# Attention on VectorE: the low half of a pair behind the next pair's third scores, the third copy of transposed probabilities ahead of the queries

## The chip, the cores and the metric

The kernel runs on one core of a Trainium2 chip. The metric is the device time of one execution in microseconds (us), the median of several runs. The work is laid out on five engines that run side by side and meet only at semaphores: TensorE (PE; its weight loads are listed as PEld), VectorE (DVE), ScalarE (ACT), GpSimd (POOL) and SyncE (SP), which issues the transfers.

## The reference

The program is a two-layer encoder on 16 meta tokens and 512 frames, width 1024: an S5 state-space mixer and a gated FFN with a short convolution in the first layer; windowed attention with sinks and the same FFN in the second. Only the attention concerns us:

```python
def sink_attend(q, k, v, bias, sink):
    s = jnp.einsum('bnqkgd,bnskd->bnkgqs', q.astype(f32), k.astype(f32)) * (HEAD_DIM ** -0.5)
    s = s + bias[None]
    sk = sink[None, None, :, :, None, None]
    m = jnp.maximum(jnp.max(s, axis=-1, keepdims=True), sk)
    p = jnp.exp(s - m)
    p = p / (jnp.sum(p, axis=-1, keepdims=True) + jnp.exp(sk - m))
    o = jnp.einsum('bnkgqs,bnskd->bnqkgd', p, v.astype(f32))
...
    return jnp.concatenate([o_meta, o_real], axis=1) @ w_o
```

There are 16 heads, 4 key/value heads, chunks of 64 frames; each chunk sees 16 meta tokens, its own chunk and the one before (144 keys).

## The kernel before

Every dense product is made of three, since each float32 operand is split in a high and a low half: hi*hi, hi*lo and lo*hi. ScalarE makes the high half of a weight tile (`w_hi`), GpSimd the low half (`w_lo`). One *slab* (L1151 to L1172) is a product over 8 such tiles: 6 matmuls a tile, 48 in all.

The attention works through 8 pairs of heads, `hp` = 0 to 7. Pairs 0, 1, 6 and 7 are written out, pairs 2 to 5 run in a loop of two pairs a turn. On TensorE (L1304 to L1357) one pair is, in this order:

1. scores, in three groups t = 0, 1, 2 of three chunks, one PSUM bank each (L1308, 9 matmuls, one row `L1308 ... x18` or `x9` in the views);
2. seven of the eight tiles of the *next* pair's query slab (L1313). The last pair has no next one; in its place stand seven tiles of the first output slab (L1319), which multiplies `ao_hi` and `ao_lo` of pairs 0 to 6 by `w_o`, and waits ahead of its first matmul for the low half of pair 6 (L1318);
3. transposes of the probabilities of groups 0 and 1 (L1324, L1325), then the eighth tile of the query slab, then the transposes of group 2;
4. the products with the values, groups 0, 1, 2 (L1337, L1338). Each waits for the copies of its transposed probabilities (L1330). Ahead of product 2 stands also the wait for the next pair's queries, `q_evicted` (L1353).

TensorE takes matmuls in this order only. VectorE does for each pair: for each group add the ALiBi bias to the scores, take the maximum and the stabiliser (`scores(t)`, L1730 to L1733); add and invert the denominators (`denominators(t)`, L1739, L1740) once ScalarE has done the group's exponentials (L943, L944); copy the transposed probabilities to SBUF (`pt`, `ptm`: L1755, L1756); scale the next pair's queries out of PSUM (`q_out`: L1718, L1721 twice); and subtract the high half of the attention output from the product (`ao_lo`: L1759, L1760), for which ScalarE must first have copied that high half (`ao_hi`: L950, L951), which it does when product 2 is done. Between denominators and transposes GpSimd multiplies the probabilities by the inverse (L1990, L1991).

VectorE also takes its instructions in the order written. Each `dve.wait_ge` below blocks all that is written behind it.

Of the kernel before, what the change touches and what calls it, by code (L numbers as in the profile page):

```python
# [31 lines left out]
ALU = mybir.AluOpType  # L32
# [5 lines left out]
META = 16  # L38
L = SEQ + META
# [25 lines left out]
HP = HEADS // 2  # L65
# [13 lines left out]
GRP = 3  # L79
# [21 lines left out]
class Chain:  # L101
# [22 lines left out]
    def link(self, ins):  # L124

        self.did(ins)
        self.sync()
# [11 lines left out]
def trunk(nc, x, meta, s5_norm, s5_lambda_re, s5_lambda_im, s5_log_step, s5_b_re, s5_b_im, s5_c_re, s5_c_im,  # L139
# [64 lines left out]
    f32 = lambda ap: ap.bitcast(F32)  # L204

    def tile_of(t, m, a=0, b=L):

        return t[:, m, a:b] if isinstance(m, int) else t[:, bass.ds(m, 1), a:b].rearrange("p a n -> p (a n)")

    def column(t, m):  # L210
        return t[:, m:m + 1] if isinstance(m, int) else t[:, bass.ds(m, 1)]
# [101 lines left out]
    ao_hi = tiles(zb.put("ao_hi", KD * L, F32R), KD)  # L313
    ao_lo = tiles(zb.put("ao_lo", KD * L, F32R), KD)
# [22 lines left out]
    with ctx:  # L337
        sem = lambda name: ctx.enter_context(nc.semaphore(name))

        slot = [ctx.enter_context(nc.psum_tensor(f"slot{n}", [P, 2, 512], F32)) for n in range(4)]  # L340
# [57 lines left out]
        pt_full, pt_copied, pv_done, ao_hi_done, ao_lo_done = (  # L398
            sem(n) for n in ("pt_full", "pt_copied", "pv_done", "ao_hi_done", "ao_lo_done"))
# [1020 lines left out]
        def _(dve):  # L1420
            chain = Chain(dve, dve_chain)
            tt, ts, stt = nc.vector.tensor_tensor, nc.vector.tensor_scalar, nc.vector.scalar_tensor_tensor
# [184 lines left out]
            def update(p, m, e, g, last_slab):  # L1607

                dve.wait_ge(slab_used, last_slab)
                first, product = {"dn0": (0, acc_of), "o": (LIVE, live_of), "dn1": (META, real_of)}[p]  # L1610
                hm = halves(tile_of(h, m, first))
                tt(hm, product(e), hm, ALU.add).then_inc(h_done[p], 1)  # L1612
                if g is not None:
                    dve.wait_ge(x_hi_done[p], m + 1)
                    stt(tile_of(xa_lo, m), tile_of(h, m), column(gain(g), m), f32(tile_of(xa_hi, m)),
                        ALU.mult, ALU.subtract).then_inc(x_lo_done[p], 1)

            def inverse_rms(p, scaled=False):
                dve.wait_ge(stat_read[p], 1)
                nc.vector.reciprocal(rinv[:, :], rinv[:, :]).then_inc(rinv_ready[p], 1)  # L1620
                dve.wait_ge(rinv_ready[p], 1)
                if scaled:
                    ts(rinv8[:, :], rinv[:, :], HD ** -0.5, None, ALU.mult).then_inc(rinv_ready[p], 1)

            def loop_2(n, body):

                body(0, 0)
                body(1, 1)
                k0 = chain.k
                with dve.Fori(1, n // 2) as i:  # L1630
                    for e in range(2):
                        body(dve.snap(i * 2 + e), e)
                assert chain.k == k0, "the chain does not count here"
# [63 lines left out]
            def attention():  # L1697
                inverse_rms("dn0", scaled=True)
                dve.wait_ge(rinv_ready["dn0"], 2)
                for q in range(4):  # L1700
                    dve.wait_ge(slab_used, S_KV + 2 * q + 2)
                    tt(halves(kvt[:, q, :]), acc_of(q), halves(rinv[:, :]), ALU.mult).then_inc(kv_evicted, 1)
                    for k in range(2 * q, 2 * q + 2):
                        dve.wait_ge(xq_hi_done, k + 1)
                        stt(xq_lo[:, k, :], h[:, k, :], gain(G_ATT)[:, k:k + 1], f32(xq_hi[:, k, :]),
                            ALU.mult, ALU.subtract).then_inc(xq_lo_done, 1)
                dve.wait_ge(dist_set, 1)
                bank = [slot[1][:, 0, :], slot[1][:, 1, :], slot[2][:, 0, :]]

                def q_out(hp, e):  # L1710

                    dve.wait_ge(slab_used, hp * 2 + (S_Q + 2))
                    if not isinstance(hp, int) or hp >= 2:
                        dve.wait_ge(scores_done, (hp - 1) * GRP)
                    for x in range(2):
                        part = slice(x * HD, (x + 1) * HD)

                        tt(qt[part, e, 0:NCH, x, :].rearrange("p (a n) f -> p a n f", a=2),  # L1718
                           slot[0][part, :, Q_LEAD:Q_LEAD + SEQ // 2].rearrange("p a (n f) -> p a n f", f=CH),
                           rinv8[part, META:L].rearrange("p (a n f) -> p a n f", a=2, f=CH), ALU.mult)  # L1720
                        ins = tt(qt[part, e, NCH, x, LIVE:META], slot[0][part, 0, 0:Q_LEAD], rinv8[part, LIVE:META], ALU.mult)  # L1721
                    ins.then_inc(q_evicted, 1)

                def heads(hp, e, ahead):
                    def scores(t):

                        three = slice(GRP * t, GRP * (t + 1))
                        dve.wait_ge(scores_done, hp * GRP + (t + 1))
                        s = prob[:, e, three, :]
                        link(stt(s, dist[:, three, :], column(negslope, hp),  # L1730
                                 bank[t][:, 0:GRP * KEYS].rearrange("p (n j) -> p n j", n=GRP), ALU.mult, ALU.add))
                        link(nc.vector.reduce_max(mneg[:, e, three], s, AX.X))  # L1732
                        ts(mneg[:, e, three], mneg[:, e, three], column(sink, hp), -1.0, ALU.max, ALU.mult  # L1733
                           ).then_inc(m_ready, 1)

                    def denominators(t):
                        three = slice(GRP * t, GRP * (t + 1))
                        dve.wait_ge(exp_done, hp * GRP + (t + 1))
                        link(tt(rden[:, e, three], den[:, e, three], esnk[:, e, three], ALU.add))  # L1739
                        nc.vector.reciprocal(rden[:, e, three], rden[:, e, three]).then_inc(rden_ready, 1)  # L1740

                    scores(0)
                    scores(1)
                    denominators(0)
                    scores(2)
                    denominators(1)
                    denominators(2)
                    for t in range(GRP):
                        if ahead and t == GRP - 1:
                            q_out(hp + 1 if isinstance(hp, int) else dve.snap(hp + 1), 1 - e)  # L1750
                        three = slice(GRP * t, GRP * (t + 1))
                        dve.wait_ge(pt_full, hp * GRP + (t + 1))
                        if t == 0 and (not isinstance(hp, int) or hp >= 1):
                            dve.wait_ge(pv_done, hp)
                        copy(pt[:, three, :], bank[t][:, 0:GRP * P].rearrange("p (n q) -> p n q", n=GRP))  # L1755
                        copy(ptm[0:GRP * META, t, :], bank[t][0:GRP * META, GRP * P:(GRP + 1) * P]  # L1756
                             ).then_inc(pt_copied, 1)
                    dve.wait_ge(ao_hi_done, hp + 1)
                    tt(tile_of(ao_lo, hp, META, L), slot[2][:, 1, :], f32(tile_of(ao_hi, hp, META, L)), ALU.subtract)  # L1759
                    tt(tile_of(ao_lo, hp, 0, META), slot[3][:, 0, 0:META], f32(tile_of(ao_hi, hp, 0, META)), ALU.subtract  # L1760
                       ).then_inc(ao_lo_done, 1)

                dve.wait_ge(pads_zero, 1)
                q_out(0, 0)
                heads(0, 0, True)
                heads(1, 1, True)
                per = 2 * (GRP * 3)
                with dve.Fori(1, KVH - 1) as j:
                    chain.loop(j, per)
                    for e in range(2):  # L1770
                        heads(dve.snap(j * 2 + e), e, True)
                chain.leave(KVH - 2, per)
                heads(HP - 2, 0, True)
                heads(HP - 1, 1, False)
                loop_2(KD, lambda m, e: update("o", m, e, G_FFN[1], m * 2 + (S_O + 2)))

            up_x_low(KD - 1)
            up("up0", 0, "glu")
            loop_2(KD, lambda m, e: update("dn0", m, e, G_KV, m * 4 + (S_DN0 + 4)))
            attention()  # L1780
            up("up1", 1, "o")
            def out_update(m, e):
# [262 lines left out]
```

## Time and profile before

| | us |
|---|---|
| median of 3 runs | 1246.01 (1244.96 to 1254.84) |
| the profiled execution's own time | 1247.18 |
| its span, first to last instruction | 1245.4 |
| PE busy | 1170.7 (94%) |
| DVE busy | 502.4 (40%) |
| ACT busy | 489.3 (39%) |
| POOL busy | 638.7 (51%) |
| the eight pairs, first scores to the end of the last pair (704.3 to 809.3) | 105.0 |

### The profile page before, as it was taken

How to read it: one execution, taken by the hardware profiler on the slowest of the kernel's cores; microseconds unless marked ns; L12 is line 12 of the kernel's file. 1: busy time of each engine (PE TensorE's matmuls, PEld its weight loads, DVE VectorE, ACT ScalarE, POOL GpSimd, SP SyncE). 2: the span in 40 equal slices, each digit the busy share in tenths (PEclk: the TensorE clock that was granted, in tenths of full speed). 3: DMA queues.
4: the chain of work that ended last, by engine and by line, in shares of the span. 5: the costliest groups of instructions: out<-in, count | busy, mean ns of one | idle time of the engine just before them, and what ended most of it. 6: DMA issues, size and time to landing. Idle time of an engine off the chain costs nothing.

```text
span 1245.4 us, 27161 instructions
## 1 busy us (share of the span) xinstructions
PE 1170.7 (94%) x9970; PEld 1142.4 (92%) x9970; DVE 502.4 (40%) x855; ACT 489.3 (39%) x885; POOL 638.7 (51%) x539
## 2 busy tenths in 40 slices
PE   4559999999999999999999999899999999999996
PEld 3448788999999999999999998899999999999996
DVE  8573422125444444420113677634444444430111
ACT  3851214334444444432234345444444444432222
POOL 2857004554555555565544434475555555555551
PEclk9555659999999999999999999999999999999998
DMA  7351334332332332333322423232333333333321
GB/s 144 100 83 44 79 80 157 88 89 81 96 87 86 92 91 84 97 107 92 93 82 69 113 66 76 75 94 82 99 85 96 89 92 93 92 111 94 92 69 68
DMA packets 226162, 112.34 MB, mean 90 GB/s; under 512 B 40151, under 2 KB 223335, under 8 KB 225911
## 3 DMA queue, kind: packets, MB, share of 16 engines
q1 hardware_dynamic: 220181, 105.91, 30.9%
q10 hardware_dynamic: 5924, 5.66, 1.9%
q8 instruction: 37, 0.61, 0.2%
q14 instruction: 20, 0.16, 0.0%
HBM read 101.48 MB, written 5.87 MB: 86 GB/s over the span
## 4 chain that ended last, share of the span: by engine, by line
PE 85%; ACT 5%; DVE 5%; issue 2%; DMA 1%; POOL 1%; ACTq 0%; SPq 0%; DVEq 0%; POOLq 0%
PE slot L1168 75%; PE slot L1100 3%; PE slot L1096 3%; DMA craw<-in_s_c_im 1%; ACT prob L944 1%; DVE pt L1755 1%; DVE qt L1718 1%; DVE mneg L1732 1%; DVE prob L1730 1%; ACT xn L686 1%; PE slot L1038 1%; PE slot L1081 0%; PE slot L1066 0%; PE slot L1018 0%; PE slot L1050 0%
## 5 line engine op out<-in xcount | busy, mean ns | idle before, releaser
L1876 POOL TENSOR_TENSOR w_lo<-raw,w_hi 128x512 fp32r<-128x512 f32 (+2 forms) x312 | 431.3, 1385 | 457.6 <-ACT w_hi L628 422.4
L628 ACT ACTIVATE w_hi<-raw 128x512 fp32r<-128x512 f32 (+2 forms) x308 | 202.4, 662 | 391.6 <-PE slot L1168 389.4
L1168 PE MATMUL slot<-xa_hi,w_hi 128*128 128x264 f32 (+1 forms) x1472 | 298.7, 284 | 0.9 <-DVE xa_lo L1637 0.9
L1168 PE MATMUL slot<-xa_hi,w_lo 128*128 128x264 f32 (+1 forms) x1472 | 298.5, 284 | 0.0
L1168 PE MATMUL slot<-xa_lo,w_hi 128*128 128x264 f32 (+1 forms) x1472 | 298.2, 284 | 0.0
L1168 PEld LDWEIGHTS slot<-xa_hi,w_hi 128*128 128x128 f32 x1472 | 229.0, 189 | 1.3 <-issue 1.1
L1168 PEld LDWEIGHTS slot<-xa_lo,w_hi 128*128 128x128 f32 x1472 | 228.3, 189 | 0.0
L1168 PEld LDWEIGHTS slot<-xa_hi,w_lo 128*128 128x128 f32 x1472 | 227.8, 189 | 0.0
L1168 PE MATMUL slot<-act_hi,w_hi 128*128 128x264 f32 (+1 forms) x704 | 141.8, 282 | 0.0
L1168 PE MATMUL slot<-act_lo,w_hi 128*128 128x264 f32 (+1 forms) x704 | 141.6, 282 | 0.0
L1168 PE MATMUL slot<-act_hi,w_lo 128*128 128x264 f32 (+1 forms) x704 | 141.3, 282 | 0.0
L1666 DVE TENSOR_TENSOR slot<-slot,rinv 128x528 f32<-128x528 f32 (+1 forms) x88 | 62.5, 710 | 166.7 <-PE slot L1168 166.5
L1168 PEld LDWEIGHTS slot<-act_lo,w_hi 128*128 128x128 f32 x704 | 108.5, 188 | 0.0
L1168 PEld LDWEIGHTS slot<-act_hi,w_lo 128*128 128x128 f32 x704 | 108.3, 188 | 0.0
L1168 PEld LDWEIGHTS slot<-act_hi,w_hi 128*128 128x128 f32 x704 | 108.2, 188 | 0.0
L1612 DVE TENSOR_TENSOR h<-slot,h 128x528 f32 (+5 forms) x24 | 16.8, 698 | 221.5 <-PE slot L1168 221.5
L1669 DVE SCALAR_TENSOR_TENSOR cbuf<-slot,conv_w,cbuf 128x528 f32<-128x528 f32 (+1 forms) x88 | 66.8, 759 | 86.3 <-ACT cbuf L854 86.3
L1671 DVE SCALAR_TENSOR_TENSOR cbuf<-slot,conv_w,cbuf 128x528 f32<-128x528 f32 (+1 forms) x88 | 66.8, 760 | 11.5 <-DVE cbuf L1669 1.7
L854 ACT ACTIVATE cbuf<-slot,conv_w 128x528 f32<-128x528 f32 (+1 forms) x88 | 61.1, 695 | 22.7 <-DVE slot L1666 22.3
L1923 POOL TENSOR_TENSOR act_lo<-abuf,act_hi 128x528 f32 (+3 forms) x44 | 57.9, 1315 | 17.3 <-ACT act_hi L863 17.3
L859 ACT ACTIVATE slot<-cbuf 128x528 f32<-128x528 f32 (+1 forms) x44 | 26.8, 609 | 77.3 <-DVE cbuf L1671 77.3
L1168 PE MATMUL slot<-xg_hi,w_hi 128*128 128x264 f32 x256 | 53.4, 290 | 1.8 <-POOL w_lo L1876 1.8
(287 smaller groups left out, 1594.5 us busy)
## 6 DMA issues: line engine op xcount, KB each, us to landing
raw<-in_ffn_w_up SPq DMA_DIRECT2D x176, 256.0 KB, 2.9
raw<-in_ffn_w_down SPq DMA_DIRECT2D x32, 384.0 KB, 3.5
raw<-in_ffn_w_down SPq DMA_DIRECT2D x32, 320.0 KB, 3.2
raw<-in_s_w_glu SPq DMA_DIRECT2D x32, 256.0 KB, 2.8
toep<-zeros SPq DMA_DIRECT2D x4, 1024.0 KB, 10.1
raw<-in_w_q SPq DMA_DIRECT2D x16, 256.0 KB, 3.2
raw<-in_w_o SPq DMA_DIRECT2D x16, 256.0 KB, 2.9
gelu_scratch<-gy ACTq DMA_DIRECT2D x8, 264.0 KB, 2.1
```

The source lines that it names most:

```text
L628: run(buffer_of(w_hi_all, buf, nk), buffer_of(raw_all, buf, nk), ACT.Copy).then_inc(hi_done, 1)
L854: run(cbuf[:, q, real:L], ubuf_of(q)[:, 2 + real:L + 2], ACT.Copy, scale=w).then_inc(tap_done[p], 1)
L859: run(ubuf_of(0)[:, 2 + real:L + 2], cbuf[:, 0, real:L], ACT.Silu).then_inc(silu_done[p], 1)
L1096: mm(o[x], toep[:, g, :], u5[:, g, :], start=True, stop=False)
L1100: ins = mm(o[x], cpow[r][part, 4 * k + n, 1:T + 1, :].rearrange("p k h -> p (k h)"), zst[part, k % 3, r, n, :], start=False, stop=r == 1)
L1168: ins = mm(slot[dst][:, half, 0:b - a], w, xx[:, k, a:b], start=k == 0 and n == 0, stop=k == nk - 1 and n == 2)
L1612: tt(hm, product(e), hm, ALU.add).then_inc(h_done[p], 1)
L1666: tt(halves(ubuf_of(q)[:, 2 + live:L + 2]), (acc_of, live_of)[l](q), halves(rinv[:, live:L]), ALU.mult).then_inc(up_evicted[p], 1)
L1669: link(stt(cbuf[:, q, real:L], ubuf_of(q)[:, 1 + real:L + 1], w(q, 1), cbuf[:, q, real:L], ALU.mult, ALU.add))
L1671: ins = stt(cbuf[:, q, real:L], ubuf_of(q)[:, real:L], w(q, 0), cbuf[:, q, real:L], ALU.mult, ALU.add)
L1876: tt(buffer_of(w_lo_all, buf, nk), buffer_of(raw_all, buf, nk), f32(buffer_of(w_hi_all, buf, nk)), ALU.subtract).then_inc(lo_done, 1)
L1923: tt(tile_of(act_lo, m, real), abuf[:, real:L], f32(tile_of(act_hi, m, real)), ALU.subtract).then_inc(act_lo_done[p], 1)
```

## The change

Two moves in VectorE's program, none on any other engine. `out_low(hp)` (the two `ao_lo` subtractions and their wait for `ao_hi`) leaves the end of pair `hp` and stands in pair `hp + 1` behind `denominators(1)`, so behind the third scores and ahead of `denominators(2)`; that of the last pair stands behind the last pair. And `q_out` leaves the place between the second and third copy and stands behind the third.

```diff
+                def out_low(hp):
+                    dve.wait_ge(ao_hi_done, hp + 1)
+                    tt(tile_of(ao_lo, hp, META, L), slot[2][:, 1, :], f32(tile_of(ao_hi, hp, META, L)), ALU.subtract)
+                    tt(tile_of(ao_lo, hp, 0, META), slot[3][:, 0, 0:META], f32(tile_of(ao_hi, hp, 0, META)), ALU.subtract
+                       ).then_inc(ao_lo_done, 1)
+
...
                     denominators(0)
                     scores(2)
                     denominators(1)
+                    if not isinstance(hp, int) or hp >= 1:
+                        out_low(hp - 1 if isinstance(hp, int) else dve.snap(hp - 1))
                     denominators(2)
                     for t in range(GRP):
-                        if ahead and t == GRP - 1:
-                            q_out(hp + 1 if isinstance(hp, int) else dve.snap(hp + 1), 1 - e)
...
                         copy(pt[:, three, :], bank[t][:, 0:GRP * P].rearrange("p (n q) -> p n q", n=GRP))
                         copy(ptm[0:GRP * META, t, :], bank[t][0:GRP * META, GRP * P:(GRP + 1) * P]
                              ).then_inc(pt_copied, 1)
-                    dve.wait_ge(ao_hi_done, hp + 1)
-                    tt(tile_of(ao_lo, hp, META, L), slot[2][:, 1, :], f32(tile_of(ao_hi, hp, META, L)), ALU.subtract)
-                    tt(tile_of(ao_lo, hp, 0, META), slot[3][:, 0, 0:META], f32(tile_of(ao_hi, hp, 0, META)), ALU.subtract
-                       ).then_inc(ao_lo_done, 1)
+                    if ahead:
+                        q_out(hp + 1 if isinstance(hp, int) else dve.snap(hp + 1), 1 - e)
...
                 heads(HP - 2, 0, True)
                 heads(HP - 1, 1, False)
+                out_low(HP - 1)
```

VectorE in pair 1, from the last denominators to the end of the pair, in the kernel before (`rden` is the inverted denominator, `pt` and `ptm` the transposed probabilities, `qt` the scaled queries, `ao_lo` the low half):

```order
L1739 TENSOR_TENSOR rden<-den,esnk 128x3 [waits exp_done]
L1740 RECIPROCAL rden<-rden 128x3 [waits dve_chain]
L1755 COPY pt<-slot 128x384 [waits pv_done,pt_full]
L1756 COPY ptm<-slot 48x128
L1755 COPY pt<-slot 128x384 [waits pt_full]
L1756 COPY ptm<-slot 48x128
L1718 TENSOR_TENSOR qt<-slot,rinv_148 64x8x64 [waits scores_done,slab_used]
L1721 TENSOR_TENSOR qt<-slot,rinv_148 64x4
L1718 TENSOR_TENSOR qt<-slot,rinv_148 64x8x64
L1721 TENSOR_TENSOR qt<-slot,rinv_148 64x4
L1755 COPY pt<-slot 128x384 [waits pt_full]
L1756 COPY ptm<-slot 48x128
```

The same stretch of pair 1 in the changed kernel (its line numbers are six higher), with the low half of pair 0 ahead of it:

```order
L1726 TENSOR_TENSOR ao_lo<-slot,ao_hi 128x512 [waits ao_hi_done]
L1727 TENSOR_TENSOR ao_lo<-slot,ao_hi 128x16
L1745 TENSOR_TENSOR rden<-den,esnk 128x3 [waits exp_done]
L1746 RECIPROCAL rden<-rden 128x3 [waits dve_chain]
L1761 COPY pt<-slot 128x384 [waits pv_done,pt_full]
L1762 COPY ptm<-slot 48x128
L1761 COPY pt<-slot 128x384 [waits pt_full]
L1762 COPY ptm<-slot 48x128
L1761 COPY pt<-slot 128x384 [waits pt_full]
L1762 COPY ptm<-slot 48x128
L1718 TENSOR_TENSOR qt<-slot,rinv_148 64x8x64 [waits scores_done,slab_used]
L1721 TENSOR_TENSOR qt<-slot,rinv_148 64x4
```

The four query rows went behind the third copy, and the two `ao_lo` rows, which stood at the end of the pair, now stand ahead of the last denominators of the next one.

TensorE in the last pair, the same in both kernels: the scores, and behind them the output slab with its waits:

```order
L1308 MATMUL slot<-kcur,qt 128x144 x9
L1168 MATMUL slot<-ao_hi,w_hi 128x258 [waits hi_done,ao_lo_done,lo_done,ao_hi_done,q_evicted]
L1168 MATMUL slot<-ao_hi,w_hi 128x258
L1168 MATMUL slot<-ao_lo,w_hi 128x258 x2
L1168 MATMUL slot<-ao_hi,w_lo 128x258 x2
```

Nothing moved here; what moved is the instruction on VectorE that raises `ao_lo_done` for pair 6.

## Rows read from the trace of the kernel before

**Rows 1.** The page, its 40 slices: clock granted to TensorE.

```profile
PEclk9555659999999999999999999999999999999998
```

**Rows 2.** Busy time by stretch (us): PE, PEld, DVE, ACT, POOL, clock, DMA.

```profile
742.62:755.81 13.19, 12.35 (x149) 11.48 (x146) 9.40 (x27) 6.17 (x25) 5.62 (x8) 1.00 0.26 45
```

**Rows 3.** Who waited for whom, 700 to 812 us: total, times, longest.

```profile
DVE ao_lo L1759 <- ACT ao_hi L951: 15.1, 8, 2.1
DVE rden L1739 <- ACT prob L944: 10.3, 8, 1.3
```

**Rows 4.** Timeline of pair 0, PE and DVE.

```profile
704.31 2.47 PE L1308 MATMUL slot<-kcur,qt 128*128 128x144 f32 x18 [1.37 <-ACT vtok L934]
...
711.68 0.49 PE L1324 MATMUL slot<-ident,prob 128*128 128x128 f32 x3
...
716.10 0.34 PE L1337 MATMUL slot<-pt,vcur 128*64 128x64 f32 x4 [0.42 <-DVE ptm L1756]
...
705.35 0.66 DVE L1730 SCALAR_TENSOR_TENSOR prob<-dist,negslope,slot 128x432 f32<-128x432 f32 x1 [1.83 <-PE slot L1308]
...
711.86 0.16 DVE L1739 TENSOR_TENSOR rden<-den,esnk 128x3 f32<-128x3 f32 x1 [1.29 <-ACT prob L944]
...
712.32 0.56 DVE L1755 COPY pt<-slot 128x384 f32<-128x384 f32 x1
...
713.65 0.67 DVE L1718 TENSOR_TENSOR qt<-slot,rinv 64x512 f32<-64x512 f32 x1
...
715.21 0.56 DVE L1755 COPY pt<-slot 128x384 f32<-128x384 f32 x1
```

**Rows 5.** Timeline of pair 3, in the loop, PE and DVE.

```profile
742.62 2.47 PE L1308 MATMUL slot<-kcur,qt 128*128 128x144 f32 x18
...
752.57 0.55 PE L1324 MATMUL slot<-ident,prob 128*128 128x128 f32 x3 [0.29 <-POOL probm L1991]
...
755.06 0.34 PE L1337 MATMUL slot<-pt,vcur 128*64 128x64 f32 x4 [0.24 <-DVE ptm L1756]
...
743.68 0.69 DVE L1759 TENSOR_TENSOR ao_lo<-slot,ao_hi 128x512 f32 x1 [1.96 <-ACT ao_hi L951]
...
744.37 0.66 DVE L1730 SCALAR_TENSOR_TENSOR prob<-dist,negslope,slot 128x432 f32<-128x432 f32 x1
...
751.01 0.16 DVE L1739 TENSOR_TENSOR rden<-den,esnk 128x3 f32<-128x3 f32 x1 [1.29 <-ACT prob L944]
```

**Rows 6.** Timeline of pair 7, the last, PE and DVE.

```profile
795.25 2.47 PE L1308 MATMUL slot<-kcur,qt 128*128 128x144 f32 x18
797.47 0.50 PE L1168 MATMUL slot<-ao_hi,w_hi 128*128 128x258 f32 x2
...
802.61 0.49 PE L1324 MATMUL slot<-ident,prob 128*128 128x128 f32 x3
...
804.82 0.55 PE L1324 MATMUL slot<-ident,prob 128*128 128x128 f32 x3 [1.01 <-POOL probm L1991]
...
806.86 0.33 PE L1337 MATMUL slot<-pt,vcur 128*64 128x64 f32 x4
...
805.51 0.56 DVE L1755 COPY pt<-slot 128x384 f32<-128x384 f32 x1 [0.57 <-PE slot L1325]
```

**Rows 7.** PE after two early idles; one stretch (columns of Rows 2); end of half speed.

```profile
56.11 0.46 PE L1078 MATMUL slot<-same,dsame 128*128 128x128 f32 x2 [2.69 <-ACT win L704]
64.88 0.77 PE L1078 MATMUL slot<-same,dsame 128*128 128x128 f32 x2 [3.13 <-ACT win L704]
...
56.75:57.00 0.25, 0.25 (x16) 0.17 (x7) 0.25 (x2) 0.00 (x0) 0.25 (x1) 0.67 1.01 293
63.50:63.75 0.25, 0.00 (x0) 0.00 (x0) 0.25 (x1) 0.25 (x1) 0.00 (x0) 0.82 1.00 299
...
178.39 0.81 PE L1168 MATMUL slot<-xg_hi,w_hi 128*128 128x264 f32 x2
...
182.95 0.48 PE L1168 MATMUL slot<-xg_lo,w_hi 128*128 128x264 f32 x2
```

## Prediction, made before the changed kernel was run

> **What bounds the kernel now.** I read the page first: TensorE is busy for 94% of the span and its clock stands at the upper level, 2.4 GHz, from the sixth slice or so to the end [rows 1]. What the change moves is VectorE work, so it can only count where TensorE waits. The view by stretch shows that even in the attention TensorE is busy 12.35 us of a pair's 13.19 us [rows 2]: 0.84 us a pair is the most that a perfect order could give, 5.9 us over the seven pairs that have a successor. Then the chain of waits on VectorE: it stands idle 15.1 us in 8 waits for the high half and 10.3 us in 8 waits for the last exponentials of a pair [rows 3]. The first is the wait that the change takes off the path to the next scores; the second is the hole that it fills. Last, the timeline of three pairs, where I measure everything from T, the start of a pair's scores on TensorE.
>
> **The path of a pair.** Pair 0 is the natural experiment, since no low half stands ahead of its scores: VectorE starts on them at T + 1.04 (705.35 - 704.31), is at the last denominators at T + 7.55 (711.86), makes the first two copies from T + 8.01 (712.32), scales queries from T + 9.34 (713.65), makes the third copy from T + 10.90 (715.21), and TensorE begins product 2 at T + 11.79 (716.10), after a wait for that copy [rows 4]. From product 2 to the next scores it takes 0.75 us (755.06 to 755.81, where the next stretch begins) [rows 2, 5]. In pair 3 the low half comes first: it starts at T + 1.06, the scores at T + 1.75 (744.37), the last denominators at T + 8.39 (751.01), product 2 at T + 12.44 [rows 5]. So the low half costs 0.7 us of chain, and after it TensorE waits.
>
> **Move 1, the low half, in pairs 1 to 6.** VectorE's scores start at T + 1.04 in every pair, as in pair 0. The two subtractions take 0.69 us from the start of the first to what follows it (743.68 to 744.37), about 0.78 us to their end (an estimate, with the small one's tail) [rows 5]. They go in front of a wait of 1.29 us for the exponentials, seen in pair 0 and in pair 3 alike [rows 4, 5]. 0.78 fits in 1.29, the high half has been ready for 5 us by then, so I price them there at nothing; if ScalarE were 0.5 us faster, the cover would be gone and the rest would be paid. Last denominators: scores start + 6.51 in a written-out pair (711.86 - 705.35), + 6.64 in the loop (751.01 - 744.37), hence T + 7.55 and T + 7.68.
>
> **Move 2, queries behind the third copy.** Both are awaited by TensorE ahead of product 2, so their order matters only through idle time between them. The third copy cannot start before the transposes of group 2, and these need GpSimd's multiplication: from the last denominators to those transposes 1.56 us (751.01 to 752.57) [rows 5], from there to the copy 0.69 us (804.82 to 805.51, where VectorE did wait for it) [rows 6]. So the third copy starts at T + 7.55 + 1.56 + 0.69 = T + 9.80, while the second is over at T + 9.35: VectorE idles 0.45 us that it filled with queries before. Copy 0.67 (half of 712.32 to 713.65), queries 1.53 (713.65 to 715.21, less the gap behind them), 0.15 for TensorE to wake (716.10 less 0.74 of copy less 715.21) [rows 4]: product 2 at T + 12.15, in the loop T + 12.28. With 0.75 to the next scores a pair takes **12.90 us** written out and **13.03 us** in the loop.
>
> Sum over pairs 0 to 6: 3 x 12.90 + 4 x 13.03 = 90.82 us, against 795.25 - 704.31 = 90.94 us [rows 4, 6]. **-0.1 us**: what the low half gives (0.5 to 0.7 us a pair), the queries' new place takes back. Bounds: the low half's price for pairs like pair 0 (12.54 us each) would give -3 us, which needs the queries off the path and so is a rival; a wake of TensorE later by 0.15 us in each pair, since in the loop it now waits for `q_evicted` in an instruction of its own, gives +1 us.
>
> **The last pair, where the move costs.** There TensorE's first instruction behind the scores is the output slab, and it waits for the low half of pair 6. Now that half was ready when the scores were done, and the slab began at T + 2.22 (797.47) without a wait [rows 6]. In the changed kernel it stands behind the third scores and denominators(1) of pair 7. VectorE is free there 1.29 us ahead of the last denominators, at T + 7.55 - 1.29 = T + 6.26 [rows 4]; plus 0.78 and 0.15, the slab begins at **T + 7.2**: TensorE stands still for 5.0 us. Queued behind the waiting matmul are all transposes and products of pair 7, though the probabilities are ready: p of group 0 and 1 wait for nothing else. The slab takes 5.14 us (797.47 to 802.61), transposes start at T + 12.34; 0.64 us later the first copy (711.68 to 712.32) [rows 4, 6], two more at 0.67 each; the third one starts at T + 14.32, and 0.89 later (715.21 to 716.10) product 2, T + 15.21. Before, T + 11.61 (806.86). **+3.6 us**. Of the 5.0 us, 1.4 come back: the waits for GpSimd and between copies inside the pair are gone. What follows (high half, low half, output slabs) depends on product 2 alone, and TensorE is full there, so nothing is caught up.
>
> **The clock.** Trace: in the early stage the clock fell to 1.2 GHz in an idle of 3.13 us (it is at 0.82 of full speed in 63.50 to 63.75, so it fell inside that quarter), and just behind one of 2.69 us (0.67 in 56.75 to 57.00) [rows 1, 7]. An idle of 5.0 us with nothing on TensorE is longer than both, so I expect the fall. The price is read from the start of the GLU slabs: pairs of matmuls at 0.44 us each from 178.39 to 182.95, ten of them in 4.56 us, where the output slab takes 5.14 us for 21 pairs, 0.245 each [rows 6, 7]: 4.56 - 2.45 = **+2.1 us**, all in the slab, which is on the path. Ends: 0 (no fall) and 5.1 (the whole slab at half speed); I take 2.1, the only dense stretch that the trace shows at the lower level.
>
> The Trainium skill ("TensorE: Matmul & The Clock Gate", HAM oscillation) has it that a wait long enough puts the array back to half rate and that it must earn full rate again; it speaks against this change. By it the sum is +5.6, without it +3.5; that this case's trace agrees is seen in the 3.13 us idle, in work that was sparser than here.
>
> **Sum.** -0.1 + 3.6 + 2.1 = **+5.6 us**. Against the profiled execution's 1247.18 (span 1245.4) that is 1252.8; that execution lies 1.2 us above the median, so for the median 1246.01 + 5.6 = **1251.6 us**.
>
> **Rivals.**
> - *The clock stays up* (20%): everything else as above, 1249.5. For it: the attention is dense work until T + 2.2, unlike the early stage. Against: both early idles were shorter and were followed by a fall.
> - *Faster than before* (6%): the queries turn out not to be awaited, so that seven pairs run at pair 0's 12.54 us or at TensorE's own 12.35. Place: the wait ahead of product 2. Price: 7 x 12.35 = 86.5, that is -4.5; with +3.6 and no fall of the clock 1245.1. It decides from a gain of 0.51 us a pair upwards (3.6 / 7; 0.81 with the fall). Against: product 2 has `q_evicted` in its waits, and the queries now end last.
> - *Dearer last pair* (10%): the lower clock lasts through slab and transposes, or is left late as after the early idles: +5.1 in place of +2.1, 1254.6; with +1 in the loop 1255.6.
> - *The low half does not fit in its hole* (7%): the wait's register work in the loop, or GpSimd's multiplication beside it, pushes the last denominators out by 0.3 us in six pairs: +1.8, 1253.4.
> - The forecast itself 57%.
>
> That the change does not do what it says I leave out: the order of rows shows both moves.
>
> **Numbers.** Range 1248.2 to 1255.0: from the clock staying up with a little more gained in the loop, to the dearer last pair; the rest covers the runs' own spread, whose highest was 1254.84. A measurement of this kernel tells about 1% (12.5 us) from no change. None of the cases reaches that: within 1% 0.95, slower by over 1% 0.04 (a price missed altogether), faster 0.01.
>
> **What would show it.** In the profile after: TensorE idle near 5 us ahead of the first `ao_hi` matmul of pair 7, released by VectorE's `ao_lo`; a granted clock below 1.00 in the two or three us behind it; product 2 of pairs 0 to 6 released by VectorE's `qt`, no longer `ptm`; no wait of TensorE for GpSimd's `probm` ahead of the second transposes; pairs of 12.9 and 13.0 us; the 8 waits for the high half shrunk to one; VectorE's wait for the last exponentials at 0.5 us. The prediction is wrong if product 2 doesn't wait, or if TensorE's idle ahead of the slab is under 4 us.

## The result and the profile after

The changed kernel takes 1254.25 us (median of 22 runs, 1248.86 to 1260.14) against 1247.32 us for the kernel before in 22 runs beside it: ratio 1.0056, 95% interval 1.004 to 1.0073. That is 7.0 us slower (5.0 to 9.1), clear of noise and under 1%. Before, three runs had been known, with a median of 1246.01; the 22 runs of before lie between 1239.72 and 1255.24, so a single one tells nothing of a change of this size, and the stretches inside the profiles have to.

The profiled execution took 1254.53 us, its span 1252.7 us, 7.3 more than before. The page after, busy time and clock; TensorE has no more work than before (1170.7 us there). Its clock stands at 9 from the seventh slice on, as before [rows 1], but for one slice, the 26th (783 to 814 us), which reads 8:

```profile
PE 1169.1 (93%) x9970; PEld 1142.9 (91%) x9970; DVE 503.0 (40%) x855; ACT 489.5 (39%) x885; POOL 638.0 (51%) x539
PEclk9575669999999999999999999899999999999998
```

That one digit, 8 where the kernel before has 9, is all that the page shows of what happened: the slice is 31 us long and holds pair 7. The added idle isn't seen in it at all, since TensorE's busy share reads 8 in that slice in both kernels.

Who waited for whom, 700 to 820 us of the changed kernel (total, times, longest), to be read against [rows 3]:

```profile
DVE prob L1736 <- PE slot L1308: 15.7, 8, 2.2
DVE pt L1761 <- PE slot L1325: 10.8, 8, 7.3
POOL w_lo L1881 <- DVE ao_lo L1727: 7.9, 1, 7.9
PE slot L1337 <- DVE qt L1721: 5.3, 7, 0.9
DVE rden L1745 <- ACT prob L944: 5.3, 8, 1.3
...
PE slot L1168 <- issue: 4.7, 1, 4.7
...
DVE ao_lo L1726 <- ACT ao_hi L951: 1.8, 1, 1.8
...
PE slot L1324 <- POOL probm L1996: 0.9, 4, 0.3
```

And three rows of the kernel before, 700 to 812 us, to hold against them:

```profile
PE slot L1324 <- POOL probm L1991: 3.8, 11, 1.0
PE slot L1337 <- DVE ptm L1756: 1.9, 7, 0.4
DVE prob L1730 <- PE slot L1308: 1.8, 1, 1.8
```

VectorE no longer waits for the high half, 15.1 us in 8 waits before, but for that of pair 7; the hole ahead of the last denominators went from 10.3 to 5.3 us, since the low half fills it. VectorE's idle at the start of a pair didn't vanish: it now waits there for TensorE's scores (15.7 us, 1.8 before), and what is won is that its work on them starts earlier. Beside that three things are new. TensorE waits seven times for the queries (5.3 us), where it waited for the third copy (1.9 us). VectorE waits for transposes: 7.3 us once, in pair 7, for those of group 0, and 3.5 us in the seven pairs ahead of it, for those of group 2. And TensorE stands still for 4.7 us once, in front of line 1168.

Pair 0 of the changed kernel, timeline of PE and DVE, against [rows 4]:

```profile
705.41 2.47 PE L1308 MATMUL slot<-kcur,qt 128*128 128x144 f32 x18 [1.37 <-ACT vtok L934]
...
714.54 0.55 PE L1324 MATMUL slot<-ident,prob 128*128 128x128 f32 x3
717.49 0.34 PE L1337 MATMUL slot<-pt,vcur 128*64 128x64 f32 x4 [0.70 <-DVE qt L1721]
...
712.97 0.16 DVE L1745 TENSOR_TENSOR rden<-den,esnk 128x3 f32<-128x3 f32 x1 [1.29 <-ACT prob L944]
...
715.23 0.56 DVE L1761 COPY pt<-slot 128x384 f32<-128x384 f32 x1 [0.41 <-PE slot L1325]
...
715.90 0.67 DVE L1718 TENSOR_TENSOR qt<-slot,rinv 64x512 f32<-64x512 f32 x1
```

In pair 0 only the queries' place differs. The third copy starts at T + 9.82, after an idle of 0.41 us, the queries at T + 10.49, product 2 at T + 12.08, released by the queries: 0.29 us later than before.

Pair 7 of the changed kernel, PE and DVE, against [rows 6]:

```profile
796.70 2.47 PE L1308 MATMUL slot<-kcur,qt 128*128 128x144 f32 x18
803.83 0.77 PE L1168 MATMUL slot<-ao_hi,w_hi 128*128 128x258 f32 x2 [4.67 <-issue]
...
811.29 0.49 PE L1324 MATMUL slot<-ident,prob 128*128 128x128 f32 x3
...
814.24 0.34 PE L1337 MATMUL slot<-pt,vcur 128*64 128x64 f32 x4
...
802.88 0.66 DVE L1726 TENSOR_TENSOR ao_lo<-slot,ao_hi 128x512 fp32r<-128x512 f32 x1
803.46 0.17 DVE L1727 TENSOR_TENSOR ao_lo<-slot,ao_hi 128x16 fp32r<-128x16 f32 x1
804.25 0.17 DVE L1745 TENSOR_TENSOR rden<-den,esnk 128x3 f32<-128x3 f32 x1 [0.62 <-ACT prob L944]
811.92 0.56 DVE L1761 COPY pt<-slot 128x384 f32<-128x384 f32 x1 [7.30 <-PE slot L1325]
```

The output slab began at T + 7.13, 0.20 us after the small subtraction ended (803.46 + 0.17). The view calls this wait "issue", that is, it names no releaser for this matmul with its five semaphores; the DVE rows show which it was, and the experiments confirm it. The seven tiles took 7.46 us instead of 5.14, for this reason (busy time by stretch, changed kernel, the columns of [rows 2]; the clock follows POOL):

```profile
796.70:803.83 7.13, 2.47 (x21) 2.28 (x19) 5.51 (x15) 4.74 (x22) 1.84 (x4) 0.89 0.13 39
802.00:802.50 0.50, 0.00 (x0) 0.00 (x0) 0.46 (x2) 0.29 (x2) 0.36 (x2) 0.78 0.00 0
803.83:811.29 7.46, 7.46 (x43) 7.46 (x44) 0.34 (x2) 1.42 (x4) 4.27 (x7) 0.65 0.24 70
809.00:809.50 0.50, 0.50 (x6) 0.50 (x6) 0.00 (x0) 0.00 (x0) 0.00 (x0) 0.89 0.82 245
```

TensorE's clock was at 2.4 GHz until 802.3 (0.78 in 802.00 to 802.50), 3.1 us into the idle, fell to 1.2 GHz, and rose at 809.1 (0.89 in 809.00 to 809.50), 5.3 us into the slab.

**Where the 7.3 us of the two spans are.** First scores to first scores of pair 7: 796.70 - 705.41 = 91.29 against 90.94, +0.35. Scores of pair 7 to its product 2: 17.54 against 11.61, +5.93. From there to the end of the span 438.46 against 438.54 (1252.7 - 814.24, 1245.4 - 806.86), -0.08. And +1.10 before the first scores (705.41 against 704.31), where the program is the same in both; in the eleven profiles of this study this start lies between 704.02 and 708.43. So the change itself costs 6.2 us, which the 22 runs' 7.0 (5.0 to 9.1) contains.

### The profile page after: what moved, and what is told of

The parts are those of the page before. It is cut to its first block, busy times and chain, and to the rows that moved or that the text cites. A ratio compares the mean times of both kernels' runs of the same rounds, so it can differ in the third digit from the quotient of the medians.

```text
span 1252.7 us, 27161 instructions
## 1 busy us (share of the span) xinstructions
PE 1169.1 (93%) x9970; PEld 1142.9 (91%) x9970; DVE 503.0 (40%) x855; ACT 489.5 (39%) x885; POOL 638.0 (51%) x539
## 3 DMA queue, kind: packets, MB, share of 16 engines
q10 hardware_dynamic: 5924, 5.66, 1.8%
## 4 chain that ended last, share of the span: by engine, by line
PE 84%; issue 4%; ACT 3%; DVE 3%; POOL 3%; DMA 1%; ACTq 0%; SPq 0%; POOLq 0%; DVEq 0%
PE slot L1168 74%; PE slot L1100 3%; PE slot L1096 3%; POOL w_lo L1881 1%; ACT xn L686 1%; PE slot L1308 1%; POOL prob L1995 1%; DMA xt<-in_x 1%; PE slot L1038 1%; PE slot L1050 0%; PE slot L1081 0%; ACT gy L739 0%; PE slot L1324 0%; DVE qt L1718 0%; PE slot L1078 0%
```

## The experiments

All kernels differ only in the attention, so each is read by the same stretches: the seven pairs with a successor, pair 7 from its scores to product 2, and their sum. Each ratio is to runs of the kernel before made beside it, whose median was 1247.32 us for the changed kernel, 1247.79 for e1 to e4 and 1249.00 for e5 to e7, so medians of different groups are not compared with each other. Times in us.

| kernel | pairs 0 to 6 | slab begins | 7 tiles | product 2 | sum | median / ratio to before |
|---|---|---|---|---|---|---|
| before | 90.94 | T + 2.22 | 5.14 | T + 11.61 | 102.55 | |
| changed | 91.29 | T + 7.13 | 7.46 | T + 17.54 | 108.83 | 1254.25 / 1.0056 (1.004 to 1.0073) |
| e1_last_early | 91.24 | T + 2.21 | 5.14 | T + 11.60 | 102.84 | 1249.17 / 1.0013 (0.9982 to 1.0044) |
| e2_low_last_early | 88.06 | T + 2.21 | 5.15 | T + 11.60 | 99.66 | 1244.82 / 0.9976 (0.9959 to 0.9994) |
| e3_queries_only | 94.49 | T + 2.22 | 5.14 | T + 11.60 | 106.09 | 1251.61 / 1.0033 (1.0005 to 1.0061) |
| e4_busy_wait | 91.20 | T + 7.13 | 5.13 | T + 15.21 | 106.41 | 1253.50 / 1.0047 (1.0025 to 1.0068) |
| e5_low_only | 88.07 | T + 7.13 | 6.63 | T + 16.71 | 104.78 | 1251.45 / 1.0022 (0.9996 to 1.0049) |
| e6_low_late_wait | 88.08 | T + 2.22 | 5.66 | T + 11.16 | 99.24 | 1244.65 / 0.9956 (0.9928 to 0.9985) |
| e7_both_late_wait | 91.27 | T + 2.21 | 5.67 | T + 11.16 | 102.43 | 1249.73 / 0.9994 (0.9967 to 1.0022) |
| e8_half_busy | 91.26 | T + 7.14 | 6.64 | T + 16.73 | 107.99 | one run |
| e9_keys_first | 90.95 | T + 7.14 | 7.32 | T + 17.40 | 108.35 | one run |

The executions of one kernel spread over 6 to 19 us, and already the first scores start anywhere from 704.02 to 708.43 us; that is why the medians confirm the sums only roughly, while the stretches of two kernels that should agree do so within 0.1 us (pairs 0 to 6: 91.20 to 91.29 in five kernels with both moves, 88.06 to 88.08 in three with the low half's alone), though each was profiled once.

### Undoing pair 6's part

```diff
-                    if not isinstance(hp, int) or hp >= 1:
+                    if not isinstance(hp, int) or 1 <= hp < HP - 1:
                         out_low(hp - 1 if isinstance(hp, int) else dve.snap(hp - 1))
...
                 heads(HP - 2, 0, True)
+                out_low(HP - 2)
                 heads(HP - 1, 1, False)
```

> The changed kernel with one thing undone: the low half of pair 6 stands again at the end of pair 6, ahead of pair 7's scores; pairs 0 to 5 and the queries' place are as changed. Measure: from the first scores of pair 0 to product 2 of pair 7 (before 102.55 us, changed 108.83). Theory (the loss is the output slab's wait in pair 7 and the clock that falls in it): pairs 0 to 6 stay at 91.3 us, pair 7 returns to 11.6, together 102.9; TensorE's idle of 4.7 us and the stretch at the lower clock are gone; time 5.9 us under the changed kernel, within 1 us of before. Rival (the loss is spread over the pairs, by queries that end late): the stretch stays near 107 us or more.

Pairs 0 to 6 stayed at 91.24, pair 7 went back to 11.60, sum 102.84, 5.99 under the changed kernel. TensorE's wait of 4.67 us is gone, and the time is that of before (1.0013, 0.9982 to 1.0044). One instruction pair on VectorE, 0.8 us of work, carries nearly the whole loss: 5.99 of 6.28 us. The rival is out.

### Each move alone

e2 is e1 with the queries back between the second and third copy:

```diff
                     for t in range(GRP):
+                        if ahead and t == GRP - 1:
+                            q_out(hp + 1 if isinstance(hp, int) else dve.snap(hp + 1), 1 - e)
...
-                    if ahead:
-                        q_out(hp + 1 if isinstance(hp, int) else dve.snap(hp + 1), 1 - e)
```

> The low half's move alone, without pair 6's: queries again between the second and third copy, low halves of pairs 0 to 5 behind the next pair's denominators(1), that of pair 6 at the end of pair 6. Theory (the queries' new place takes back what the low half gives): written-out pairs at pair 0's 12.54 us, the loop's at 12.67, together 88.3 over pairs 0 to 6, and 99.9 us to product 2 of pair 7 against 102.55 before; about 2.6 us faster than before. Rival (the low half's wait was hidden anyway, or comes back elsewhere): 102 us or more, no gain.

The pairs took 12.55, 12.54, 12.62, 12.60, 12.61, 12.60 and 12.54 us: what pair 0 took in the kernel before (12.54), within 0.08. Faster than before, 0.9976 (0.9959 to 0.9994). VectorE and TensorE in pair 1 of e2:

```profile
716.57 2.47 PE L1308 MATMUL slot<-kcur,qt 128*128 128x144 f32 x18
...
717.61 0.66 DVE L1736 SCALAR_TENSOR_TENSOR prob<-dist,negslope,slot 128x432 f32<-128x432 f32 x1 [1.94 <-PE slot L1308]
```

The scores' work on VectorE starts 1.04 us behind TensorE's, as pair 0 did; with the low half ahead of it it had been 1.5 to 1.75 in the kernel before. In the loop's pairs it is 1.15.

e3 is the kernel before with the queries behind the third copy:

```diff
-                        if ahead and t == GRP - 1:
-                            q_out(hp + 1 if isinstance(hp, int) else dve.snap(hp + 1), 1 - e)
...
+                    if ahead:
+                        q_out(hp + 1 if isinstance(hp, int) else dve.snap(hp + 1), 1 - e)
                     dve.wait_ge(ao_hi_done, hp + 1)
```

> The queries' move alone on the kernel before: third copy ahead of the queries, low half at the end of each pair as before. Theory: VectorE's idle of 0.4 us ahead of the third copy is added to every pair that has a successor while the low half still delays the scores: pair 0 12.86 us, the written-out others 13.3, the loop's 13.5 to 13.9; 94.9 us over pairs 0 to 6 against 90.94, pair 7 unchanged at 11.6: 106.5 us, 4 us slower than before. Rival (the third copy earlier releases TensorE earlier): 102.5 us or less.

94.49 us for pairs 0 to 6 (94.9 expected), slower, 1.0033 (1.0005 to 1.0061). Pair 1 of e3, the two waits that the move makes, VectorE's for the transposes and TensorE's for the queries:

```profile
728.16 0.55 PE L1324 MATMUL slot<-ident,prob 128*128 128x128 f32 x3 [0.29 <-POOL probm L1991]
731.10 0.34 PE L1337 MATMUL slot<-pt,vcur 128*64 128x64 f32 x4 [0.69 <-DVE qt L1721]
...
728.85 0.56 DVE L1753 COPY pt<-slot 128x384 f32<-128x384 f32 x1 [0.57 <-PE slot L1325]
```

So the low half gives 2.88 us over seven pairs (90.94 to 88.06), the queries' new place takes 3.55 without it (90.94 to 94.49) and 3.2 with it (88.06 to 91.24). So the two moves nearly cancel. They are not quite independent: one by one they would add up to +0.67, together they make +0.35.

### TensorE kept busy through its wait

The changed kernel, with 19 score matmuls done again into a bank that nothing reads:

```diff
                     else:
+                        for n in range(19):
+                            mm(slot[3][:, 1, 0:KEYS],
+                               qt[:, e, n % NCH].rearrange("p x f -> p (x f)"), kcur[:, n % NCH, :],
+                               start=True, stop=True)
                         pe.wait_ge(q_evicted, HP)
```

> The changed kernel with 19 score matmuls of pair 7 done once more into an unused PSUM bank, ahead of the output slab's wait, so that TensorE is busy in the 4.7 us in which it stood still; their result is read by nothing. They take about 4.7 us (0.247 each), so the slab still begins near T + 7.1. Theory (part of the loss is the lower clock, which the idle brings): the granted clock stays at 1.00, the seven tiles of the slab take 5.14 us instead of 7.46, product 2 at T + 15.2 and the stretch 106.5 us, 2.3 under the changed kernel. Rival (the clock falls for another reason, or the matmuls after a wait are slow by themselves): 7.4 us for the slab again.

Busy time by stretch of e4, from the scores to the slab, and the slab:

```profile
798.54:805.68 7.14, 7.13 (x60) 6.95 (x57) 5.51 (x15) 4.74 (x22) 1.85 (x4) 1.00 0.13 38
805.67:810.80 5.13, 5.12 (x42) 5.13 (x43) 0.34 (x2) 1.43 (x4) 4.30 (x7) 1.00 0.11 30
```

The slab began as late, T + 7.13, but the clock stayed at 1.00, the slab took 5.13 us, product 2 came at T + 15.21, the prediction's number for a wait without a fall. The two parts of the loss are thus split: 3.60 us for standing still, 2.33 for the clock that fell meanwhile. Work thrown away made pair 7 2.33 us shorter; the medians (1.0047 against 1.0056) are too coarse to show it.

### The low half alone, with pair 6's

e5 is the changed kernel with the queries back in their old place (the diff of e2, without that of e1).

> The low half's move alone, pair 6's with it; the queries between the second and third copy as before. Theory (the two moves and the last pair add up, each by its own mechanism): pairs 0 to 6 take 88.1 us, pair 7 stands still and loses its clock as in the changed kernel, product 2 at T + 17.5: 105.6 us to product 2 of pair 7, 3 us slower than before though seven pairs are 2.9 us faster. Rival (the last pair's loss hangs on the queries' place): pair 7 nearer to 11.6.

Pairs 0 to 6 as expected, 88.07. Pair 7 stood still as long, 4.66 us, but the slab took 6.63 us and not 7.46, so the sum was 104.78 and not 105.6. Stretches of e5: the idle, the slab's first part, its middle, its end:

```profile
797.35:802.01 4.66, 0.00 (x1) 0.03 (x1) 4.15 (x13) 4.06 (x20) 1.84 (x4) 1.00 0.00 0
802.01:802.66 0.65, 0.65 (x5) 0.65 (x6) 0.19 (x2) 0.65 (x3) 0.26 (x2) 0.84 0.00 0
802.66:805.90 3.24, 3.24 (x17) 3.24 (x17) 0.15 (x1) 0.78 (x2) 3.01 (x4) 0.51 0.00 0
805.90:808.64 2.74, 2.74 (x25) 2.74 (x24) 0.00 (x0) 0.00 (x0) 0.99 (x2) 1.00 0.53 156
```

Here the clock was still up at the end of the idle and fell 0.4 us after TensorE had gone on; in the changed kernel it fell 3.1 us into the same idle. So TensorE worked at 1.2 GHz for 3.4 us here (802.45 to 805.87) and for 5.3 there, and the price of the fall is 1.5 us here and 2.3 there, for the same wait. What set the moment of the fall is left open; no run varies it on purpose.

### The slab asks for pair 6 only where it needs it

```diff
-                        pe.wait_ge(ao_hi_done, HP - 1)
-                        pe.wait_ge(ao_lo_done, HP - 1)
-                        slab(S_O, (KC, KC), 0, 0, ao_hi, ao_lo, tokens=LIVE_TOKENS, part=(0, HP - 1))
+                        def low_ready(k):
+                            if k == 0 or k == HP - 2:
+                                pe.wait_ge(ao_hi_done, HP - 2 if k == 0 else HP - 1)
+                                pe.wait_ge(ao_lo_done, HP - 2 if k == 0 else HP - 1)
+                        slab(S_O, (KC, KC), 0, 0, ao_hi, ao_lo, ready=low_ready, tokens=LIVE_TOKENS, part=(0, HP - 1))
```

e6 has this and the low half's move alone:

> The low half's move alone, and in pair 7 the output slab waits at its first tile only for pair 5's low half and at its seventh tile for pair 6's. Theory (the slab stands still only because it asks for pair 6 at its first tile): slab at T + 2.2, six tiles in 4.4 us, half a us of wait until T + 7.1, seventh tile, transposes at T + 7.9; the clock stays at 1.00; since the last denominators are at T + 7.55 and not T + 8.01, product 2 at T + 11.15: 99.2 us to product 2 of pair 7, 3.3 us faster than before and 0.5 under the version in which pair 6's half stayed. Rival (the slab's late start isn't what costs): product 2 near T + 17.

TensorE and VectorE of e6 in pair 7:

```profile
793.38 2.47 PE L1308 MATMUL slot<-kcur,qt 128*128 128x144 f32 x18
800.46 0.47 PE L1168 MATMUL slot<-ao_hi,w_hi 128*128 128x258 f32 x2 [0.28 <-DVE ao_lo L1729]
802.51 0.55 PE L1326 MATMUL slot<-ident,prob 128*128 128x128 f32 x3 [0.21 <-POOL probm L1998]
...
800.15 0.17 DVE L1729 TENSOR_TENSOR ao_lo<-slot,ao_hi 128x16 fp32r<-128x16 f32 x1
```

Six tiles run under the wait; what is left of it stands at the seventh, 0.28 us, and here the view does name VectorE's `ao_lo`. The clock stays at 1.00. Product 2 at T + 11.16, sum 99.24 (99.2 expected): 3.3 us under before. It beats the kernel before also in the runs, 1244.65 us, ratio 0.9956 (0.9928 to 0.9985), and the changed kernel by 9.6 us of the sum.

e7 has the same wait in the changed kernel, with both moves:

> The changed kernel with the output slab's wait for pair 6's low half at its seventh tile. Theory: pairs 0 to 6 as changed, 91.3 us, pair 7 as above, product 2 at T + 11.15: 102.4 us, the time of before. Rival: as above.

Sum 102.43, ratio 0.9994 (0.9967 to 1.0022): no gain over before, since the queries' place still takes what the low half gives.

### How long an idle

e8 is e4 with 9 matmuls in place of 19.

> The changed kernel with 9 idle-filling score matmuls in place of 19, into the unused bank: TensorE stands still for about 2.7 us, from T + 4.4 to T + 7.1. Theory A (an idle of the length that in the early stage was followed by a fall, 2.69 us, is enough): clock 0.50 in part of the slab, which takes 7.0 to 7.5 us. Theory B (an idle behind dense work has to be longer than one behind sparse work): clock 1.00, slab 5.14 us, product 2 at T + 15.2.

Stretches of e8: filled time, idle, start of the slab, its middle, its end:

```profile
798.54:803.23 4.69, 4.67 (x39) 4.46 (x36) 3.38 (x9) 2.72 (x12) 0.07 (x1) 1.00 0.23 61
803.23:805.68 2.45, 0.00 (x1) 0.03 (x1) 2.13 (x7) 2.02 (x11) 1.77 (x4) 1.00 0.00 0
...
806.54:810.04 3.50, 3.50 (x19) 3.50 (x19) 0.00 (x0) 0.56 (x2) 3.49 (x5) 0.54 0.00 0
810.04:812.32 2.28, 2.28 (x19) 2.28 (x19) 0.00 (x0) 0.00 (x0) 0.51 (x2) 0.96 0.63 184
```

An idle of 2.45 us behind dense work was enough: the clock fell 1.1 us after TensorE had gone on (at 806.8), stayed down until 810.2, and the slab took 6.64 us. My range for the case A (7.0 to 7.5) was too high, but B is out: the dense work before the idle did not protect it. The idle of 1.66 us behind pair 7, in before, the changed kernel and e1, was followed by no fall: the clock is at 1.00 in the ten us after it. Between 1.66 and 2.45 us no run of the attention has an idle.

### The wait behind the wait

e9 is the changed kernel with two waits of TensorE at product 2 in the other order:

```diff
                     if ahead:
-                        pe.wait_ge(q_evicted, hp + 2)
                         if e == 1:
                             pe.wait_ge(k_in, j * 96 + 192)
+                        pe.wait_ge(q_evicted, hp + 2)
```

> The changed kernel with TensorE's wait for the next keys ahead of its wait for the queries at product 2, in place of behind it. Theory (the pairs of the loop that take 13.24 us and not 13.09 pay for the wait that stands behind the one on which TensorE is held): the odd pairs of the loop come down to 13.1, 0.3 us in all. Rival (the difference is in VectorE's chain): 13.24 stays.

The loop's pairs took 13.10, 13.09, 13.08 and 13.09 us, where the changed kernel had 13.11, 13.28, 13.09 and 13.24. Pair 3 of e9, TensorE's wait at product 2, 0.70 where the odd pairs of the loop had 0.92 (pair 3) and 0.88 (pair 5), first in e9, then in the changed kernel:

```profile
755.27 0.34 PE L1337 MATMUL slot<-pt,vcur 128*64 128x64 f32 x4 [0.70 <-DVE qt L1721]
```

```profile
756.75 0.34 PE L1337 MATMUL slot<-pt,vcur 128*64 128x64 f32 x4 [0.92 <-DVE qt L1721]
```

0.34 us in all, against 0.25 to 0.32 when the other kernels with both moves are taken for the comparison. Pair 1 of the changed kernel is written out and has the same two waits in the same old order, but for constants, and there TensorE's wait was 0.70 us without any change (product 2 at T + 12.06). So the extra time belongs to the second wait's place in the loop, where its count is computed in a register; that instructions of TensorE's sequencer are what takes it is likely, but no run shows it.

## Why the prediction was right, point by point

- **The time.** 1251.6 was predicted, range 1248.2 to 1255.0; 1254.25 is inside. The difference forecast was +5.6, measured 7.0 (5.0 to 9.1) in the runs and 6.2 in the stretches of the profile. Half of the 2.65 us between 1251.6 and 1254.25 is the base: the median of three runs, 1246.01, lay 1.3 us under that of 22.
- **The low half's hole.** Right. VectorE's scores start at T + 1.04 in e2's pair 1, the low half cost nothing in its new place, the wait for the last exponentials shrank from 1.29 to 0.62 us (0.5 forecast). The rival in which it does not fit is out: in the loop, too, the last denominators follow the scores' start by 6.65 us (6.64 forecast).
- **The queries' place.** Right: third copy at T + 9.82 (9.80 predicted), written-out pairs 12.86 us (12.90). e2 and e3 show the two opposite terms by themselves, -2.88 and +3.55; e1 against e2 gives the second as +3.18.
- **The loop's pairs** were the term furthest off: 13.03 predicted, 13.11, 13.28, 13.09 and 13.24 measured, +0.6 in all, less the 0.1 by which the written-out pairs were shorter than forecast; the sum over pairs 0 to 6 was +0.35 instead of -0.1. The prediction had named the register wait, but only as an end of its range (+1), and put it into each loop pair; it is in pairs 3 and 5 alone, and e9 shows about 0.3 us of it. The 0.06 to 0.08 us that the other two loop pairs lie above 13.03 stand in the trace. VectorE's scores start at T + 1.14 to T + 1.16 in the loop and not at T + 1.04 (the row below is of pair 4, T = 757.50), which the forecast took over from pair 0; product 2 begins 2.25 us after the third copy does and not 2.35, and the step to the next scores is 0.78 and not 0.75.

```profile
758.64 0.67 DVE L1736 SCALAR_TENSOR_TENSOR prob<-dist,negslope,slot 128x432 f32<-128x432 f32 x1 [2.17 <-PE slot L1308]
```

- **Pair 7's wait.** Right in its mechanism and size: slab at T + 7.13 (7.2 predicted), product 2 at T + 15.21 in e4 (T + 15.21 predicted). That the last number agrees to the hundredth is luck. In e4 the transposes began at T + 12.26 (12.34 predicted), and product 2 came 2.95 us after them (2.87 predicted), as in the changed kernel (811.29 to 814.24). Nor was it released by the third copy, as the prediction has it: product 2 shows no wait of its own, TensorE came to it straight from product 1.
- **The clock.** Right that it falls, and nearly what it costs: 2.33 us for 2.1. But the price is no constant: 2.3, 2.2, 1.5 and 1.5 us (slabs of 7.46, 7.32, 6.63 and 6.64 us in the changed kernel, e9, e5 and e8), for 5.3, 4.9, 3.4 and 3.4 us of the slab at 1.2 GHz. The size of the forecast was luck: its 4.56 us are the end of a longer slow stretch (the clock of the kernel before is at 0.50 already in 175 to 178 us, ahead of it), so their length says nothing of how long the clock stays down after an idle. The rule of the Trainium skill ("TensorE: Matmul & The Clock Gate", HAM oscillation), that a long enough wait drops the array to half rate, agrees with all four of these slabs. The slabs that TensorE entered without an idle (before, e1 to e4) took 5.13 to 5.15 us.
- **The rest of the 7.3 us**, 1.1, lies ahead of the first scores, in a part that the change leaves alone.
- **The rivals.** The clock staying up would have been e4's 106.41 us, the "faster" rival fell with TensorE's seven waits for the queries, the dearer last pair (+5.1 for the clock) with the 2.33 us measured.
- **The signs.** Two came out otherwise. TensorE's waits for `probm` did not all go: four are left, 0.9 us in all, ahead of the transposes of group 2 in the loop's pairs (before: eleven, 3.8 us). And the lower clock lasted 5.3 us of the slab, not two or three.

## What to carry to other kernels

When work on one engine is put off into a hole, look up every consumer of its semaphore, not only the one that it was moved away from: here the low halves of pairs 0 to 5 are awaited only by product 0 of the next pair, which came 2.8 us after pair 0's was done (725.20 to 727.97); that of pair 6 had a second consumer, at the head of TensorE's queue, with everything else of the pair behind it. Let a long product ask for each operand at the tile that needs it; in pair 7 that alone turned a loss of 5.93 us (changed) into a gain of 0.45 (e7). And count two moves of one change apart: one was worth 2.9 us, the other cost 3.2 to 3.6.

## What the runs showed of the hardware

- An idle of 2.45 us of TensorE behind dense matmuls was followed by a fall of its clock from 2.4 to 1.2 GHz (e8, one execution); one of 1.66 us was not (before, changed, e1). The fall came 3.1 us into a 4.67 us idle in the changed kernel, and 0.4 us after a 4.66 us idle in e5.
- The slower stretch ended about 5.3 us, 3.9 us and 4.6 us after the matmuls had begun again (changed kernel 809.1 less 803.83; e5 805.9 less 802.01; e8 810.24 less 805.68), and cost 1.5 to 2.3 us. A clock of 1.00 throughout an idle doesn't yet show that the idle was harmless: in e5 and e8 the fall came behind it.
- 4.7 us of matmuls whose result is thrown away, in a wait that this order of the program leaves, didn't delay the slab (T + 7.13 with and without) and kept the clock up (e4): 2.3 us won in the profile.
- In the loop, a second wait standing behind the wait that holds the engine cost TensorE 0.15 to 0.19 us each time; ahead of it, it cost nothing that the pairs show (13.09 and 13.09 us, against 13.10 and 13.08 for the pairs without it) (e9, one execution).
